# Converting the weights through two slots of their own in a hybrid decoder trunk

### What is the reference?

```python
xn = _rmsnorm(h, norm_mix)
proj = xn @ w_in                      # 1024 x 3072: q, f, v, og, ca, cg
o, s_new = _hgrn2_scan(silu(q), 1 - forget, v, log(forget), s0)
o_a = _rmsnorm(o, hgrn_out_norm) * silu(og)
u = ca * sigmoid(cg)                  # causal depthwise conv, width 31
o_b = silu(layernorm(conv(u)))
h = h + concat([o_a, o_b]) @ w_out    # 1024 x 1024
xn2 = _rmsnorm(h, norm_ffn)
h = h + (silu(xn2 @ w_ffn_gate) * (xn2 @ w_ffn_up)) @ w_ffn_down   # 1024 x 2816, twice, and back
gate = sigmoid(_rmsnorm(h, norm_ple) @ w_ple_gate)
h = h + gate * (p @ w_ple_proj)
y = _rmsnorm(h, norm_final)
```

### Which lines change?

In the first pass the ring that TensorE reads has 3 slots, and the blocks are converted in the 2 others. `need` first issues the conversion of all blocks up to 10 ahead, each with its store to scratch, and then the loads of the 3-slot ring, which in the first pass too come from the scratch tensor. For the first six blocks the second and the fourth quarter are converted by VectorE. The later passes use the ring of 5 as before.

```diff
--- before.py
+++ after.py
@@ -17,6 +17,7 @@
 NPASS = 4
 EPS = 1e-6
 RING = 5
+CLEAD = 10
 SLOT = 4096
 
 
@@ -368,27 +369,47 @@
         npass = NPASS + (1 if self.do_sample else 0)
         self.stream = [(pi, bi) for pi in range(npass) for bi in range(len(blocks))]
         self.next_load = 0
+        self.conv_next = 0
         self.pending_store = None
 
+    def nslots(self, sidx):
+        return 3 if sidx < len(self.blocks) else RING
+
+    def slot_of(self, sidx):
+        return sidx % self.nslots(sidx)
+
     def slot_view(self, sidx, blk):
-        s = sidx % RING
+        s = self.slot_of(sidx)
         return self.wring[:, s, 0:blk["KC"] * blk["NB"]].rearrange("p (k n) -> p k n", n=blk["NB"])
 
     def emit_load(self, sidx):
         P = self.P
         pi, bi = self.stream[sidx]
         blk = self.blocks[bi]
-        s = sidx % RING
+        s = self.slot_of(sidx)
+        n = blk["KC"] * blk["NB"]
+        slot_key = ("wslot", s)
+        if pi == 0:
+            self.convert_upto(bi)
+        P.dma("sync", self.wring[:, s, 0:n], self.wscr[bi, :, 0:n], reads=[("scr", bi)], writes=[slot_key],
+              key=slot_key)
+
+    def convert_upto(self, bi_max):
+        bi_max = min(bi_max, len(self.blocks) - 1)
+        while self.conv_next <= bi_max:
+            self.convert_block(self.conv_next)
+            self.conv_next += 1
+        if self.conv_next == len(self.blocks) and self.pending_store is not None:
+            self.flush_store()
+
+    def convert_block(self, bi):
+        P = self.P
+        blk = self.blocks[bi]
         KC, NB = blk["KC"], blk["NB"]
         n = KC * NB
+        s = 3 + (bi % 2)
         slot_key = ("wslot", s)
-        if pi > 0:
-            P.dma("sync", self.wring[:, s, 0:n], self.wscr[bi, :, 0:n], reads=[("scr", bi)], writes=[slot_key],
-                  key=slot_key)
-            if self.pending_store is not None:
-                self.flush_store()
-            return
-        sv = self.slot_view(sidx, blk)
+        sv = self.wring[:, s, 0:n].rearrange("p (k n) -> p k n", n=NB)
         nparts = min(4, KC)
         bounds = [(KC * q) // nparts for q in range(nparts + 1)]
         for q in range(nparts):
@@ -400,17 +421,19 @@
             P.dma("sync", stg, blk["src"][:, k0:k1, :], writes=[stkey], key=stkey)
             if q == 0 and self.pending_store is not None:
                 self.flush_store()
+            eng = "pool"
+            if bi < 6 and q % 2 == 1:
+                eng = "dve"
             if blk["fold"] is None:
-                self.cp("pool", sv[:, k0:k1, :], stg, [stkey], [slot_key])
+                self.cp(eng, sv[:, k0:k1, :], stg, [stkey], [slot_key])
             else:
-                self.tt("pool", sv[:, k0:k1, :], stg,
+                self.tt(eng, sv[:, k0:k1, :], stg,
                         blk["fold"][:, k0:k1].unsqueeze(2).to_broadcast([128, nk, NB]), ALU.mult,
                         [stkey, "vec", "fold_out"], [slot_key])
-        self.pending_store = (sidx, bi, n)
+        self.pending_store = (s, bi, n)
 
     def flush_store(self):
-        sidx, bi, n = self.pending_store
-        s = sidx % RING
+        s, bi, n = self.pending_store
         self.P.dma("sync", self.wscr[bi, :, 0:n], self.wring[:, s, 0:n], reads=[("wslot", s)],
                    writes=[("scr", bi)], key=("wslot", s))
         self.pending_store = None
@@ -418,12 +441,14 @@
     def need(self, pi, name, hold=0):
         bi = self.bidx[name]
         sidx = pi * len(self.blocks) + bi
-        lim = min(sidx + RING - 1 - hold, len(self.stream) - 1)
+        if pi == 0:
+            self.convert_upto(bi + CLEAD)
+        lim = min(sidx + self.nslots(sidx) - 1 - hold, len(self.stream) - 1)
         while self.next_load <= lim:
             self.emit_load(self.next_load)
             self.next_load += 1
         blk = self.blocks[bi]
-        return self.slot_view(sidx, blk), ("wslot", sidx % RING), blk
+        return self.slot_view(sidx, blk), ("wslot", self.slot_of(sidx)), blk
 
     def sumsq_chunk(self, src_ap, src_reads, stbank, stkey, first, last, T):
         i = self.alt("sq", [0, 1, 2])
```

### What does the profiler show before the change?

One profiled execution on the slowest core, in us unless ns is written; L12 is line 12 of the kernel. 1 busy time (PEld: TensorE's weight loads), 2 busy tenths in 40 slices (PEclk: granted clock), 3 DMA queues, 4 the chain that ended last, 5 costly groups with the idle time before them and its releaser, 6 DMA issues.

```text
span 1809.5 us, 19399 instructions; the slowest of 8 cores (1791.2 to 1809.5 us)
## 1 busy us (share of the span) xinstructions
PE 1214.8 (67%) x5926; PEld 562.2 (31%) x5926; DVE 542.4 (30%) x961; ACT 506.4 (28%) x940; POOL 457.0 (25%) x353
## 2 busy tenths in 40 slices
PE   5655388566687449985884499867844898643244
PEld 2222133222243214432432144333321343232244
DVE  3345431101433331123434321224332211233221
ACT  4312321001354331113543311134433211330132
POOL 4455045434025120012242100122321100314500
PEclk8877589887789669987896699878976899665565
DMA  6766046687531013342310124422200334263355
GB/s 198 244 234 234 22 145 215 204 226 233 209 130 69 1 47 110 120 143 107 138 70 1 47 93 143 137 93 80 93 0 30 116 116 164 70 234 85 98 182 198
DMA packets 88813, 229.68 MB, mean 127 GB/s; under 512 B 5883, under 2 KB 41275, under 8 KB 75897
## 3 DMA queue, kind: packets, MB, share of 16 engines
q1 hardware_dynamic: 85753, 219.53, 36.9%
q10 hardware_dynamic: 2960, 8.91, 1.3%
HBM read 186.81 MB, written 42.46 MB: 127 GB/s over the span
## 4 chain that ended last, share of the span: by engine, by line
PE 45%; POOL 13%; DMA 12%; ACT 9%; DVE 9%; issue 9%; SPq 2%; DVEq 0%; ACTq 0%; POOLq 0%
PE pg L206 43%; POOL wring L184 5%; DMA wstage<-w_in 3%; DMA wstage<-wd 3%; ACT fb L181 2%; POOL xn L184 2%; ACT sq L181 2%; POOL ufs L184 2%; DMA wring<-wscr 2%; SPq L62 2%; PE pg L211 2%; ACT L181 1%; DVE fb L184 1%; DMA wstage<-wg 1%; POOL hT L184 1%
## 5 line engine op out<-in xcount | busy, mean ns | idle before, releaser
L206 PE MATMUL pg<-xn,wring 128*128 128x512 bf16 (+1 forms) x2880 | 591.8, 368 | 115.0 <-DVE xn L184 39.2
L206 PEld LDWEIGHTS pg<-xn,wring 128*128 128x128 bf16 x2880 | 260.9, 105 | 443.6 <-issue 204.6
L206 PE MATMUL pg<-sq,ones_b 128*128 128x512 bf16 (+1 forms) x220 | 89.4, 426 | 215.4 <-ACT sq L181 207.2
L184 POOL TENSOR_TENSOR xn<-hT,rs 128x512 bf16<-128x512 f32 (+1 forms) x48 | 64.1, 1363 | 659.5 <-ACT rs L181 635.3
L206 PE MATMUL pg<-hid,wring 128*128 128x512 bf16 (+1 forms) x880 | 178.8, 367 | 35.2 <-POOL wring L198 25.9
L184 POOL TENSOR_TENSOR wring<-wstage,vec 128x1024 bf16<-128x1024 f32 (+1 forms) x80 | 148.6, 1865 | 191.4 <-PE pg L206 68.8
L181 ACT ACTIVATE fb<-pg 128x512 f32<-128x512 f32 (+1 forms) x195 | 99.7, 523 | 342.8 <-PE pg L206 337.8
L181 ACT ACTIVATE sq<-hT 128x512 bf16<-128x512 f32 (+1 forms) x120 | 66.5, 555 | 323.7 <-DVE hT L184 279.3
L184 DVE TENSOR_TENSOR hid<-fb,pg 128x512 bf16<-128x512 f32 (+1 forms) x110 | 65.3, 594 | 301.1 <-PE pg L206 298.0
L206 PE MATMUL pg<-ubuf,ufs 128*128 128x512 bf16 x496 | 126.6, 410 | 30.9 <-DVE ufs L184 17.3
L184 POOL TENSOR_TENSOR ufs<-ident_b,cw 128x1024 bf16<-128x1024 bf16 (+1 forms) x48 | 90.8, 1908 | 187.3 <-PE pg L206 187.1
(11 more groups left out here) (119 smaller groups left out, 1049.1 us busy)
## 6 DMA issues: line engine op xcount, KB each, us to landing
wring<-wscr SPq DMA_DIRECT2D x80, 1024.0 KB, 5.2
wring<-wscr SPq DMA_DIRECT2D x32, 704.0 KB, 5.0
wscr<-wring SPq DMA_DIRECT2D x20, 1024.0 KB, 5.0
wstage<-w_in SPq DMA_DIRECT2D x24, 512.0 KB, 10.7
wstage<-wg SPq DMA_DIRECT2D x20, 512.0 KB, 7.8
wstage<-wu SPq DMA_DIRECT2D x20, 512.0 KB, 7.3
xst<-xp SPq DMA_DIRECT2D x16, 512.0 KB, 6.6
yp<-yst ACTq DMA_DIRECT2D x16, 512.0 KB, 2.7
```

Of the source, the lines that this page charges most:

```text
L184: self.P.op(eng, lambda e: e.tensor_tensor(out=out, in0=in0, in1=in1, op=op), reads, writes)
L206: ins = e.matmul(out, lhsT=l, rhs=r, start=(start and i == 0), stop=(stop and i == n - 1))
```

### How fast was the old version?

| what | us |
|---|---|
| measured, two runs | 1844.5 and 1956.09 (median 1900.29) |
| profiled execution, its own time | 1811.09 |
| profiled execution, span of the slowest core | 1809.5 |
| PE busy | 1214.8 (67%) |
| DVE busy | 542.4 (30%) |
| ACT busy | 506.4 (28%) |
| POOL busy | 457.0 (25%) |
| HBM read / written | 186.81 MB / 42.46 MB |

### What happened to the run time?

New time over old: 1.0665, so slower.

| | before | after |
|---|---|---|
| median of all runs | 1811.31 us | 1934.56 us |
| profiled execution, span of the slowest core | 1809.5 us | 1929.0 us |
| HBM read | 186.81 MB | 215.12 MB |

The ratio to the kernel before is 1.0665, with a 95% interval of 1.0636 to 1.0695; 10 runs of before and 11 of after were taken. (Some runs were slow, with the cores of one die or of both at a lower granted clock; they count in the medians, but in no ratio.)

What follows compares the result with a forecast made beforehand. The first pass was taken as bound by delivery of converted weights; 115 - 8 + 40 - 25 - 5 = 117 us over 1811 to 1845 led to a forecast of 1940 us, range 1885 to 2005.

Steps and rivals of the forecast that it cites:

- The start: First pass: first matmul delayed about 145 us from 28.7; sixth w_in block near 220 instead of 105.6, a delay of 115.
- the price of a conversion: SyncE's queue, first pass: about 14 to 15 us for each of eleven conversions, first ring load issued near 165 us.
- VectorE's quarters shorten nothing: First-pass conversion: VectorE's quarters don't shorten the delay, since all four write one slot key and stay serial.
- 8 us of elementwise work now hidden: Recurrence and convolution behind the sixth block: unchanged, less some 8 us of elementwise work now hidden.
- Gate and up: First pass, gate and up blocks: about 28 us a pair, near 150 us in all, or 40 more.
- the 5.2 us that were taken for a load: Gate and up: each pair waits 5.2 us for a load that starts only when the pair before is done.
- The down blocks: First pass, down blocks: conversion already done, against 9.7 us a block before, so 25 us come back.
- the 6.59 that the prediction kept: Down blocks: 6.59 us of the 9.7 us a block are matmuls.
- 115 - 8 + 40 - 25 - 5 = 117: Whole kernel, in us: sixth-block delay, hidden elementwise work, gate and up, down blocks back, 5 back in the last stage.
- Passes two to five don't change: Later passes, behind the first: no change in time.

### Why the prediction of a slower kernel was right, and which of its terms were off

**The main cause.** The change puts the conversion of eleven weight blocks into SyncE's queue ahead of the first load from which TensorE can work. Each takes about 13 us there (the first ring load is issued at 146.6 us), one after the other, and TensorE's first w_in matmul moved from 28.7 to 159.4 us, its sixth block from 105.6 to 212.6: 107 of the 119.5 us by which the span grew. When the conversion ran only 3 blocks ahead while w_in was asked for, and 10 from w_out on, the sixth block started at 131.6 us and the kernel took 1871.85 us instead of 1934.56 (3.6% over the kernel before instead of 6.7%). The bytes read back were the same in both, and cutting them to an eighth left the first matmul at 156.5 us. So the order in the queue, and not the traffic, is the main cause: moving seven of the eleven conversions took 81 of the 107 us away. The last 26 us at the sixth block no run divides between the three blocks of lead that were left and the reload.

**The start: predicted 145 us, then 115 at the sixth block; measured 130.7 and 107.0.** The mechanism held, and the price of a conversion was a little high. 14 to 15 us were taken, which put the first ring load at 165 us; it was issued at 146.6. In the trace after, the staging waits follow at 17.6 us for the first block, at 12.1 to 15.2 for the other w_in blocks and at about 13 behind them. Three loads at once took a median of 13.9 us to land, where 10 were taken.

**"VectorE's quarters shorten nothing": wrong in its reason.** It was true that the four quarters stay serial. But a serial chain gets shorter when a link does: 1.24 us on VectorE for 1.90 on GpSimd, or 7.9 us over the 12 quarters. With all quarters on GpSimd the first matmul came at 158.9 us instead of 153.5 on average over the cores, and the ratio was 1.0712 instead of 1.0665; the spread of the cores and the intervals leave the size open. The prediction also did not see that these quarters stand ahead of the norm in VectorE's own order: its output was ready at 112 us instead of 31.7. That cost nothing here, behind a ring load that landed later.

**"8 us of elementwise work now hidden" by the later start: wrong.** The pause behind the last w_in block is 11.09 us after and was 11.00 before, and from the sixth block to gate and up it is 144.6 us after and was 145.0 before. The rest of the elementwise work stands in program order behind VectorE's copies out of the sixth block itself: in the kernel after the last copy runs at 221.5 us, then come four small VectorE operations, 16 exponentials on ScalarE (222.7 to 229.9) and VectorE's products, and only then the convolution's first operand, at 231.1. A longer wait ahead of the sixth block can hide none of that.

**Gate and up: predicted 40 us more; measured 31.5** (139.9 for 108.4). A pair took 25.7 us on average (386.35 to 463.42 for three) and not 28. The wait is the one that was named: SyncE can issue a pair's second load only when the pair before has freed a slot, and TensorE stands 7 to 10 us for it, more than the 5.2 us that were taken for a load. Here the ring and the reload both matter, and both were measured, though the two runs do not divide the 31.5 us: the kernel before with a first-pass ring of 3 slots, and nothing else, took 143 us for this stage; the changed kernel with an eighth of the reload took 120.

**The down blocks: predicted 25 us back; 17.5 came** (68.1 us from the first to the last before, 50.7 after). Their conversion was indeed done. The room was larger than the 25 us: from the third on the blocks follow at 5.0 us, since the 22 matmuls of one take 4.91 us and not the 6.59 that the prediction kept (the granted clock was 1.00, the level of 2.4 GHz, from 523 to 553 us; before it was 0.76 on average, between the levels of 1.2 and 2.4 GHz, in six of the first seven blocks, each of them begun after 2.7 to 4.2 us of idle wait). At that pace seven steps would have given back 33 us. But the second block waited 13.35 us for its load, which stood in the queue behind the conversion of blocks needed later. The chain of waits of the kernel after has it:

```profile
488.30 7.26 DMA wstage<-wpg
...
502.36 5.64 DMA wstage<-wpp
...
509.79 5.44 DMA wring<-wscr
```

It is the fault of the start once more, on a small scale: a later block's conversion ahead of the load that is wanted now. The prediction saw it at the start and overlooked it here; two errors of opposite sign stand behind its 25.

**The sum.** 115 - 8 + 40 - 25 - 5 = 117 was forecast; 107 - 0.4 + 31.5 - 17.5 - 6.4 = 114.2 was measured at the start of the second pass, and 119.5 at the end of the span. Four terms were off by 7 to 9 us each, two each way. That the total came closer than its parts was luck. "Passes two to five don't change" holds for passes two to four, which together took 1093.4 us before and 1094.5 after, but the sample pass took 5.4 us more, with TensorE's waits for ring loads at 26.3 us instead of 16.7. Why those loads came later stays open.

**What the lead was worth.** In the recurrence stage SyncE's queue stands still for 85.4 us, waiting for TensorE to free a slot. In the view of waits, for SyncE, 232 to 345 us of the kernel after:

```profile
SPq L118 <- PE pg L207: 85.4, 1, 85.4
```

Of the DMA queue the Trainium skill says ("DMA: Bandwidth & Descriptors", "Anatomy of one DMA — SWDGE (gpsimd) path") that the DMA engines wait on no semaphore and that the issuing sequencer does so before dispatch; the trace agrees for SyncE, whose 85.4 us held back all the conversions behind it. The room for the conversions was there. With seven conversions moved behind the first loads (3 blocks ahead in w_in, 10 from w_out on) the gain in front was 81 us and the gain at the start of gate and up 63, since VectorE then ran against GpSimd's conversions and the stage grew from 125 to 141 us. With a lead of 3 blocks everywhere the stage took 121 us, but TensorE then waited 15 us a pair in gate and up, and the kernel took 1901.68 us.

### What carries over to other kernels?

A prefetch distance is paid in an in-order queue before the first thing that is needed: count what stands ahead of the first load, at the price per item that the chain of waits shows, and ramp the distance up where the queue would be idle. A second trip through HBM and a ring that shrinks to make room for it are costs of their own, to be read where the ring turns fastest. A serial chain shared between two engines still gets shorter if one of them is quicker per link, but the links that an engine takes over also stand ahead of its own work.

### What did the runs show of the hardware?

VectorE slowed down beside GpSimd in operations that read only SBUF. In the stage in which GpSimd converted weights, a 128x512 product of two SBUF tensors took 1819 ns on average instead of 692, a 128x128 update of the state 752 instead of 387, and a copy with one SBUF input 1204 instead of 562. The 128x512 sum with one input in PSUM stayed at 688 ns, also in the four of its eight instances that ran while GpSimd was converting. The Trainium skill ("SBUF — State Buffer", "SBUF: two separate sides") states that VectorE and GpSimd share a port pair that one of them holds for a whole instruction, on VectorE's side with two SBUF inputs, against a GpSimd operation that reads SBUF, or in a two-port mode. The trace agrees as far as it goes: the longest such product took 2.19 us instead of 0.69, and the 1.5 us added are less than one GpSimd conversion of 1.9 us. Whether the slowed copies ran in a two-port mode, no run shows.

Reload and conversion together, with the loads of the prompt's input, moved 302 to 321 GB/s on each of the 8 cores from 144 to 193 us of the kernel after, with the DMA engines busy for 92 to 96% of the time. In the 48 us before that, with the conversion's loads and stores alone, they moved 238 to 251 GB/s and were busy for 69 to 73%. So while it only converted, the DMA engines were not the limit.
